# Gate times branch product kept in PSUM, and the order of VectorE's work at the start of layer 1

### What is the reference?

```python
for l in range(DEPTH):                       # DEPTH = 2
    h = x * (1.0 + sc1) + sh1                # modulation of 256 tokens x 1024
    hc = ctx * (1.0 + csc1) + csh1
    qa, ka, va, qb, kb, vb, zh, gl = split_cols(h @ w_in)
    ...                                      # three branches: ya, yb, yc
    g = jax.nn.sigmoid(gl)
    ga, gb, gc = jnp.split(g, 3, axis=-1)
    m = ga * (ya @ w_br_a) + gb * (yb @ w_br_b) + gc * (yc @ w_br_c)
    out = m @ w_out
    x = layer_norm(ALPHA * x + g1 * out, ln1_g, ln1_b)
    ...                                      # PEER
```

### What does the change do?

The product of gate and branch goes back to the branch's PSUM bank, in place of the gate's buffer in SBUF, and the addition reads it there. In layer 1 VectorE's two subtractions for the weights' lows come behind the modulation of the tokens; in layer 0 their order stays.

```diff
-        for i in range(2):
-            dve.wait_ge(high_ready, i + 1)
-            dve.tensor_tensor(w_parts[i][1][:], raw[:, i].rearrange("p k n -> p (k n)"), w_parts[i][0][:].bitcast(f32),
-                              ALU.subtract).then_inc(low_ready, 1)
+        def weight_lows():
+            for i in range(2):
+                dve.wait_ge(high_ready, i + 1)
+                dve.tensor_tensor(w_parts[i][1][:], raw[:, i].rearrange("p k n -> p (k n)"), w_parts[i][0][:].bitcast(f32),
+                                  ALU.subtract).then_inc(low_ready, 1)
+
+        if l == 0:
+            weight_lows()
         dve.wait_ge(modc_in, 64)
         for k in range(KT):
             dve.wait_ge(xt_ps, k + 1)
             ...
             ins.then_inc(h_raw, 1)
+        if l > 0:
+            weight_lows()
...
             else:
-                step(dve.tensor_tensor(sg[:, n % 4, :], sg[:, n % 4, :], ps[:, 2 + n % 2, 0:NQ], ALU.mult))
-                dve.tensor_tensor(mT[:, j, :], mT[:, j, :], sg[:, n % 4, :], ALU.add).then_inc(merged, 1)
+                product = ps[:, 2 + n % 2, 0:NQ]
+                step(dve.tensor_tensor(product, sg[:, n % 4, :], product, ALU.mult))
+                dve.tensor_tensor(mT[:, j, :], mT[:, j, :], product, ALU.add).then_inc(merged, 1)
```

### Where does the old version spend its time?

One profiled execution on the slowest core, in us unless ns is written; L12 is line 12 of the kernel. 1 busy time (PEld: TensorE's weight loads), 2 busy tenths in 40 slices (PEclk: granted clock), 3 DMA queues, 4 the chain that ended last, 5 costly groups with the idle time before them and its releaser, 6 DMA issues. The chain is left out here.

```text
span 3292.9 us, 36419 instructions
## 1 busy us (share of the span) xinstructions
PE 2274.0 (69%) x13236; PEld 1188.8 (36%) x13236; DVE 2003.1 (61%) x4957; ACT 890.9 (27%) x2054; POOL 1340.9 (41%) x905
## 2 busy tenths in 40 slices
PE   5999899887755655555665555499887576555655
PEld 3577577675411111111111111157686533111111
DVE  2334812366577787778777776534514677778775
ACT  1212732213222222222222221222543232222221
POOL 1213043414544444444444444233165355544441
PEclk8999999988977677778677778699998788777777
DMA  7712012317899999999999999573134499999997
GB/s 289 307 39 103 14 65 90 128 53 265 329 422 421 421 421 421 421 421 421 421 421 417 417 421 419 214 280 115 39 112 151 177 421 400 421 421 421 421 421 299
DMA packets 140360, 978.02 MB, mean 297 GB/s; under 512 B 18064, under 2 KB 19122, under 8 KB 23700
## 3 DMA queue, kind: packets, MB, share of 16 engines
q0 software_dynamic: 110592, 805.36, 59.2%
q1 hardware_dynamic: 26576, 169.29, 13.8%
q10 hardware_dynamic: 3012, 1.04, 0.1%
HBM read 974.48 MB, written 1.15 MB: 296 GB/s over the span
## 5 line engine op out<-in xcount | busy, mean ns | idle before, releaser
L1713 PE MATMUL ps<-arena 64*64 64x512 f32 x6144 | 1089.6, 842 | 806.2 <-ACT arena L1465 804.7
L1403 POOL DMA_INDIRECT arena<-in_peer_rows,arena x768 | 893.0, 1163 | 1023.4 <-PE ps L1713 919.1
L1601 DVE SCALAR_TENSOR_TENSOR arena<-arena 128x1024 f32<-128x1024 f32 x768 | 934.7, 1226 | 363.7 <-DMA arena<-in_peer_rows,arena 362.1
L1713 PEld LDWEIGHTS ps<-arena 64*64 64x64 f32 x6144 | 252.7, 173 | 1611.3 <-ACT arena L1465 1305.1
L640 POOL TENSOR_TENSOR mixer_w_low<-arena,mixer_w_high 128x2048 fp32r<-128x2048 f32 x66 | 308.7, 4677 | 501.1 <-ACT mixer_w_high L662 501.0
L1465 ACT ACTIVATE arena<-ident,arena 128x64 f32<-128x64 f32 x768 | 225.4, 340 | 412.4 <-DVE arena L1626 412.4
L1494 ACT ACTIVATE arena<-arena 128x2 f32<-128x2 f32 x384 | 77.9, 203 | 910.8 <-DVE arena L1601 910.2
L1626 DVE TENSOR_TENSOR arena<-arena 128x2 f32<-128x2 f32 x384 | 83.1, 216 | 150.1 <-ACT arena L1494 142.4
L360 PE MATMUL ps<-mixer_h_high,mixer_w_high 128*128 128x512 f32 (+1 forms) x704 | 152.7, 361 | 22.0 <-ACT mixer_h_high L295 11.9
L662 ACT ACTIVATE mixer_w_high<-arena 128x2048 fp32r<-128x2048 f32 x66 | 125.8, 1907 | 90.1 <-PEq L1009 85.8
L360 PE MATMUL ps<-mixer_h_low,mixer_w_high 128*128 128x512 f32 (+1 forms) x704 | 142.2, 346 | 0.0
(11 more groups left out here) (224 smaller groups left out, 3041.2 us busy)
## 6 DMA issues: line engine op xcount, KB each, us to landing
arena<-in_w_in SPq DMA_DIRECT2D x54, 1024.0 KB, 4.8
arena<-in_w_ada SPq DMA_DIRECT2D x48, 1024.0 KB, 7.6
arena<-in_peer_w_q SPq DMA_DIRECT2D x16, 1024.0 KB, 4.9
arena<-in_peer_rows,arena POOLq DMA_INDIRECT x768, 23.0
arena<-in_w_out SPq DMA_DIRECT2D x8, 1024.0 KB, 4.7
arena<-mod SPq DMA_DIRECT2D x12, 512.0 KB, 5.8
arena<-in_na_bias SPq DMA_DIRECT2D x2, 2048.0 KB, 9.6
arena<-in_w_br_a SPq DMA_DIRECT2D x4, 1024.0 KB, 4.8
```

Of the source, the lines that this page charges most:

```text
L1403: pool.indirect_dma_start(out=rows[buf_of(n)], out_offset=None, in_=table, in_offset=bass.IndirectOffsetOnAxis(ap=idx[:, t % 2, s:s + 1], ...
L1601: dve.scalar_tensor_tensor(out=rows[b][:, 0:D], in0=rows[b][:, 0:D], scalar=1.0, in1=h2[:, t, :], op0=ALU.mult, op1=ALU.mult, accum_out=ac ...
L1713: ins = pe.matmul(acc(t)[side, bank, :], diag[own, n % ND, :], rows[b][own, D + half * 512:D + (half + 1) * 512], start=n % SLOTS == 0, st ...
```

### How fast was the old version?

| | |
|---|---|
| median of 3 runs | 3297.11 us (3295.66 to 3297.63) |
| the profiled execution's own time | 3294.66 us |
| its span in the profile | 3292.9 us |
| TensorE (PE) busy | 2274.0 us, 69% |
| VectorE (DVE) busy | 2003.1 us, 61% |
| ScalarE (ACT) busy | 890.9 us, 27% |
| GpSimd (POOL) busy | 1340.9 us, 41% |
| merge stage, layer 0 | about 510 to 645 us |
| opening of layer 1 | 2114 to 2140 us |
| merge stage, layer 1 | about 2440 to 2542 us |

### Did it help?

The kernel now needs 0.53% less time.

The changed kernel takes 3279.02 us (median of 5 runs, 3276.32 to 3280.09) against 3297.11 us before in the same comparison. The ratio is 0.9947, 95% interval 0.9936 to 0.9958: about 18 us faster. The profiled execution has a span of 3274.5 us; before it was 3292.9 us.

A forecast was written before the change was run, and what follows sets the result against it. In the merges TensorE was taken to run back to back except when waiting for VectorE to release a branch bank. The terms summed as 3297 - 25 - 3 + 2 = 3271 us, range 3263 to 3281, with the opening at 0.

The forecast's parts named there:

- The main cause: Both layers' merges: VectorE's SBUF-to-SBUF additions are held by GpSimd; with the product in PSUM they take about 0.42 us (0.69 in layer 0).
- The gain in the merges: Both layers' merge stages: TensorE stops waiting for branch banks, 25 us saved, and fewer matmuls run slow, 3 us more.
- 25 us of waits: Merges: most of TensorE's idle time for the releasing addition, 9.1 us in layer 0 and 17.5 in layer 1, goes away.
- 3 us of slow matmuls: Merges, after such waits: at most eight or so matmuls are slow, about 1 us each time, some 3 us saved.
- 2 us given back by the last lows: End of the merges: VectorE's last lows stay SBUF to SBUF and can still be held by GpSimd, costing 2 us.
- The opening of layer 1: Layer 1's start: first product 4 to 5 us earlier, next loads 2.4 us later or more; net 0, within 3 us.
- The strongest way to a slower kernel: Additions still wait for GpSimd, opening's transfers start 7 us late: about 3304 us; slower by over 0.2% had chance 0.02.

### Why was the prediction right in its main cause and off in its terms?

The forecast was 3271 us (3263 to 3281). The time is 3279.02 us: inside the range, 8 us above the likeliest value. The change cut the way to the end of the last branch product by 35.2 us in the two layers' merges, and 14.9 us of that were lost again in the wait that follows.

**The main cause.** In a layer's merge TensorE makes gate and branch products, and VectorE multiplies each pair and adds the result to the sum of the branches. The gain comes from VectorE's additions, which no longer wait for GpSimd. An addition with both sources in SBUF that started beside GpSimd's 4.6 us subtraction of a weight block ended only with it, and TensorE stood still from the moment when it needed the PSUM bank that this addition releases. With one source in PSUM the longest addition fell from 4.48 to 0.69 us in layer 0 and from 4.64 to 0.42 us in layer 1. The kernel of before with that edit alone, and without the new order, took 3275.22 us against 3297.18 us. The kernel of before without the edit, but with GpSimd's subtractions of the gate and branch blocks cut to 64 of 2048 columns, took 3274.97 us in one run: its additions beside the short subtractions took 0.69 and 0.42 to 0.43 us, and those beside the untouched subtractions of the `w_out` blocks still up to 4.58 us. This is shown from both sides: take away either partner, and the addition is short.

The Trainium skill, page "SBUF — State Buffer", section "Who interferes with whom", says the same: a VectorE instruction with two SBUF inputs contends with a GpSimd instruction that reads SBUF, the ports that they share are an exclusive lock, and one with at most one SBUF input, outside the two-port modes, doesn't contend. The trace agrees: beside GpSimd's subtraction the addition took 4.57 us with two SBUF sources, and 0.42 us with one of them in PSUM.

**The gain in the merges, 25 us of waits and 3 us of slow matmuls: too small, 28 for 35.** From the merge's first gate sigmoid to the end of its last branch product, TensorE gained 10.5 us in layer 0 (209.65 to 199.13) and 24.7 us in layer 1 (133.20 to 108.51). The waits were sized well: 9.1 + 17.5 = 26.6 us of them stood in the trace, and after the change no branch product waits for an addition. The term for the slow matmuls was too small. Behind one such wait the 24 matmuls of two branch products took 4.48 us, where 48 take 5.99 us without it. The chain of the kernel before and then of the kernel after has:

```profile
2455.17 4.48 PE ps L360 x24
...
2443.11 5.99 PE ps L366 x48
```

So such a wait cost 1.5 us more and not about 1, and layer 1 had one in each of its four groups of additions, 6 us in all. The 2.6 us that are left of the 35.2 weren't traced. The view by windows shows the clock, first in the kernel before, then after (length, PE busy, granted clock, DMA share, GB/s, with the other engines between in the second):

```profile
2442.00:2466.00 24.00, 19.48 (x144) 0.93 0.38 132
```

```profile
2438.00:2463.00 25.00, 23.78 (x194) 23.09 (x193) 3.40 (x8) 9.51 (x11) 18.40 (x4) 1.00 0.48 169
```

With the waits gone TensorE was granted 1.00, the 2.4 GHz level, in this stretch; with them the mean was 0.93, so part of the stretch was at 1.2 GHz.

**2 us given back by the last lows: this is the step that failed; it was 15 us.** I saw that VectorE's last subtractions, which make the lows (low parts) of the merged tokens for the product with `w_out`, keep both sources in SBUF, but priced them as if they would lie where they lay before. Counted from layer 1's first gate sigmoid, TensorE ended the branches 24.7 us sooner, but GpSimd began its last `w_out` subtraction but one only 16.4 us sooner (116.3 for 132.7 us), since ScalarE, which makes the high part first, sat idle 4.68 us for that block to arrive. So the lows slid beside GpSimd's work. In layer 1 the last four took 9.84 us in place of 1.43, in layer 0 two pairs before the last four 5.35 and 5.47 us in place of 1.28 each. TensorE's wait before `w_out` grew from 6.75 to 18.01 us in layer 1, and in layer 0 from 8.22 to 11.90 us: 11.3 + 3.7 = 15 us given back, and 35.2 - 14.9 = 20.3 us left. With GpSimd's last two subtractions put behind the merged lows the kernel took 3266.52 us, 12.5 us less than the full change. That settles where 12.5 of these 15 us went.

The two errors have opposite signs, 7 us too little gained and 13 us too little given back, so by luck the forecast came nearer than its terms. The merges' 20.3 us are 2 more than the 18.1 us between the medians. In the two traces the first gate sigmoid of layer 0 comes 1.8 us later (429.7 for 427.9 us) after the change, though nothing ahead of it was changed, and the opening of layer 1 takes 0.2 us more; that is the difference to the 18.4 us between their spans.

**The opening of layer 1, 0 within 3 us either way: right as a whole, with two parts under-sized.** With the new order TensorE's first product came 5.7 us sooner, where 4 to 5 was forecast, but its third 0.3 us later, since VectorE's two subtractions and GpSimd's eight token lows now ran together: the latter took 13.94 us in place of 9.88. The next loads were issued 7.1 us later. The forecast had 2.4 us or more, and the time of 4.49 us for the two subtractions that it read doesn't give that number. The new order alone gave a ratio of 1.0004 (0.9995 to 1.0014), so it gained nothing. A small cost is likely: from layer 1's first load to its first gate sigmoid the three traces with the new order show 287.8 to 289.6 us, and the three without it 283.5 to 287.6, about 3 us less in the mean. Its size stays open, since these are single executions and stretches with the same instructions also differ by some us (283.5 to 287.6 us among the three without it).

**The strongest way to a slower kernel, additions that keep waiting for GpSimd with a source in PSUM too,** didn't happen: the longest of the 32 took 0.69 us.

### What carries over to other kernels?

When VectorE and GpSimd both do elementwise work from SBUF, look for a group whose maximum is far above its median and near the length of the other engine's instruction, and put one of VectorE's sources in PSUM where it is at hand. Then ask what slides in time: the next VectorE instructions with two SBUF sources can land beside the same GpSimd work and give much of the gain back (here 15 of 35 us), and a wait on GpSimd's side, for work that isn't needed yet, can get most of it (here 12.5 us). A reorder that starts the first product sooner was worth nothing here, because the last input came from the engine that the reorder slowed down.

### What did the runs show that I had not expected?

- The hold goes both ways. In the merges VectorE waited and GpSimd kept its 4.5 to 4.6 us, but for three subtractions of 4.74 to 5.02 us. In the opening GpSimd's eight short subtractions took 13.94 us in place of 9.88, 4.1 us more, about the 4.49 us that VectorE's two subtractions take alone, while VectorE's pair lost only 1.1 us (5.59 for 4.49).
- A VectorE instruction's recorded time holds its wait: an addition of 0.42 us shows as 4.57 us busy. VectorE's 2003.1 us of busy time in the kernel before hold such waits.
- A short stop of TensorE cost more behind it than I had priced: after 3.85 us of idle time the next 24 matmuls took 1.5 us more.
